# Fourteen modulation blocks of layer two computed in layer one's router part

## What was changed

Blocks 0 to 13 of layer two's modulation are loaded and computed inside layer one, between the end of its output projection and its experts: eight units while the first token tile is turned for `h2T` (in place of 22 filler matmuls), twenty more in five jobs `xr0` to `xr4` around the router, and their columns in `xc0` and `xc1`. Their loads go to places in `R1`, in the mixers' buffers and in the ring. Layer two has no blocks at its start; blocks 14 to 23 take the first ten positions among its projections, and the last six positions, beside the two attentions, are empty. The tables of units, jobs and banks are made for each layer apart. The change also shares out the norms anew: GpSimd's affine step is gone, VectorE normalises the first tile of the mixers, ScalarE takes the sums of the first two tiles at the experts' end, and the first tile's scaled expert rows are added during the last expert's gate and up products.

```diff
+EARLY_BLOCKS = 14
+EARLY_UNITS = ADA_UNITS * EARLY_BLOCKS
+EARLY_ROUND, EARLY_LOADS = 8, 8
+EARLY_JOBS = (EARLY_UNITS - EARLY_ROUND) // 4
...
-def stages():
-    blocks = iter(range(ADA_FIRST, ADA_BLOCKS))
+def stages(layer):
+    first = EARLY_BLOCKS if layer else ADA_FIRST
+    blocks = iter(list(range(first, ADA_BLOCKS)) + [None] * (first - ADA_FIRST))
     def block():
         n = next(blocks)
-        return [ada(n)] + ([mod(n - 1)] if n > ADA_FIRST else [])
-
-    s = [ada(n) for n in range(ADA_FIRST)] + [mod(n) for n in range(ADA_FIRST)] + [
+        if n is None:
+            return []
+        return [ada(n)] + ([mod(n - 1)] if n > first else [])
+
+    s = [] if layer else [ada(n) for n in range(ADA_FIRST)] + [mod(n) for n in range(ADA_FIRST)]
+    s += [
...
-          ("h2T", [], [f"h2T{d}" for d in range(DT)]),
-          ("rt", [], ["rt"]),
+          ("h2T", [], [f"h2T{d}" for d in range(DT)])]
+    s += [] if layer else [("xr0", [], ["xr0"]), ("xr1", [], ["xr1"])]
+    s += [("rt", [], ["rt"])] + ([] if layer else [("xc0", [], ["xc0"])]) + [
           ("rl", [], ["rl"]),
           ("hb", [], [f"hb{t}{h}" for t in range(NT) for h in range(2)]),
           ("cn", [], ["cn"])]
+    s += [] if layer else [(f"xr{i}", [], [f"xr{i}"]) for i in range(2, EARLY_JOBS)] + [
+        ("xc1", [], ["xc1"])]
     return s
...
+        early_place = [pair(R1, 3072), pair(R1, 5120), pair(mixers, 7168), pair(mixers, 9216), ring_pair(4), pair(mixers, 0),
+                       ring_pair(0), pair(mixers, 2048), pair(mixers, 4096), pair(R1, 5120), pair(mixers, 9216),
+                       pair(mixers, 0), ring_pair(0), pair(mixers, 2048)]
...
+        early_rows = [GR[:, 2048:3072], mixers[:, 11264:11776]] + [prm[:, 400 + 512 * i:912 + 512 * i] for i in range(EARLY_JOBS - 1)]
...
+            def load_early(i):
+
+                sp.dma_start(early_place[i], units_ada[1, 2 * i:2 * i + 2].rearrange("u p c -> p u c")).then_inc(
+                    early_loaded[i % EARLY_LOADS], 16)
...
+                if l == 0:
+                    sp.wait_ge(filled[bank("oD2")], filling(l, "oD2"))
+                    load_early(0)
+                    load_early(1)
+                    sp.wait_ge(outs_stored, nth(l, outs_stored, 6 * 16))
+                    load_early(2)
+                    sp.wait_ge(filled[bank("br73")], filling(l, "br73"))
+                    load_early(3)
+                    sp.wait_ge(out_used, nth(l, out_used, 2))
+                    load_early(4)
+                    sp.wait_ge(out_used, nth(l, out_used, 4))
+                    load_early(5)
+                    job = f"out{NT - 1}1"
+                    sp.wait_ge(filled[bank(job)], filling(l, job))
+                    load_early(6)
+                    load_early(7)
+                    for i in range(EARLY_LOADS, EARLY_BLOCKS):
+                        if i < EARLY_LOADS + 3:
+                            sp.wait_ge(early_used, {8: 2, 9: 4, 10: 8}[i])
+                        elif i == EARLY_LOADS + 3:
+                            sp.wait_ge(filled[bank("xr0")], filling(l, "xr0"))
+                        else:
+                            sp.wait_ge(filled[bank("xr1")], filling(l, "xr1"))
+                        load_early(i)
...
+                        if l == 0:
+                            sp.wait_ge(filled[bank("xr0")], filling(l, "xr0"))
...
+                def early_modulation(i, o):
+
+                    pe.wait_ge(early_loaded[i // 2 % EARLY_LOADS], 16 * (i // 2 // EARLY_LOADS + 1))
+                    settle(pe)
+                    w = early_place[i // 2][:, i % 2, :].rearrange("p (a b) -> p a b", a=DT)
+                    for k in range(DT):
+                        r = slice(GROUP * (k % GROUPS), GROUP * (k % GROUPS + 1))
+                        last = mm(o[r, :], condS[:, k, :], w[:, k, :], start=k < GROUPS, stop=k >= DT - GROUPS,
+                                  skip_group_check=True)
+                    return last
...
-                    if name in FILL_STAGE:
+                for name, us, js in now[0].stages:
+                    if name in FILL_STAGE and (l or name not in ("rt", "cn")):
...
-                            if name == "h2T" and t == 0:
+                            if name == "h2T" and t == 0 and l == 0:
+                                for n in range(EARLY_ROUND):
+                                    early_modulation(n, psum[:, n, TOK:512]).then_inc(early_used, 1)
+                                pe.wait_ge(early_rows_ready, 1)
+                            elif t == 0 and l:
                                 fill(js[0], FILL_TILE, slice(TOK, 512), free=False)
+                    elif name == "xc0":
+                        pe.wait_ge(drained[bank(name)], draining(l, name))
+                        early_columns(name, 0, early_rows[0]).then_inc(filled[bank(name)], 1)
+                    elif name[:2] == "xr":
+                        pe.wait_ge(drained[bank(name)], draining(l, name))
+                        for n in range(4):
+                            i = early_modulation(EARLY_ROUND + 4 * int(name[2:]) + n,
+                                                 psum[:, bank(name), n * P:(n + 1) * P])
+                        i.then_inc(filled[bank(name)], 1)
+                    elif name == "xc1":
+                        pe.wait_ge(drained[bank(name)], draining(l, name))
+                        for n in range(EARLY_JOBS):
+                            pe.wait_ge(early_rows_ready, 2 + n)
+                            i = early_columns(name, 4 * n, early_rows[1 + n])
+                        i.then_inc(filled[bank(name)], 1)
...
-                def affine(t, rows, turn):
-
-                    pool.wait_ge(centred_ready, nth(l, centred_ready, turn))
-                    nc.gpsimd.tensor_tensor(X[:, t, :], X[:, t, :], rows[:, 0, :], ALU.mult)
-                    pool.drain()
-                    nc.gpsimd.tensor_tensor(X[:, t, :], X[:, t, :], rows[:, 1, :], ALU.add)
-                    pool.drain().then_inc(affine_ready, 1)
-
-                pool.wait_ge(lnr_ready, nth(l, lnr_ready, 16))
-                affine(0, lnr, 1)
...
+            def statistics(t):
+
+                act.wait_ge(sum_ready, nth(l, sum_ready, t + 1))
+                F(xn1[:, t, :], X[:, t, :], ACT.Copy, scale=-1.0 / D, accum_out=nmean[:, t, 0:1])
                 act.drain()
-                F(nmean[:, t, 1:2], nmean[:, t, 0:1], ACT.Identity, scale=rstd[:, t:t + 1])
+                v = mv[:, t, 1:2]
+                F(xn1[:, t, :], X[:, t, :], ACT.Square, bias=nmean[:, t, 0:1], accum_out=v)
                 act.drain()
-                F(X[:, t, :], X[:, t, :], ACT.Identity, scale=rstd[:, t:t + 1], bias=nmean[:, t, 1:2])
-                act.drain().then_inc(centred_ready, 1)
+                F(v, v, ACT.Copy, scale=1.0 / D, bias=LN_EPS)
+                act.drain()
+                rsqrt(t, t + 1, None).then_inc(rstd_ready, 1)
...
             def norms_of_mixers():
                 load_ln_exp()
-                centre(0)
+                rsqrt(0, 1, next_var()).then_inc(rstd_ready, 1)
+                plain_norm(xn2, 0, next_var(), own_sums=True)
                 rsqrt(1, 2, next_var()).then_inc(rstd_ready, 1)
-                plain_norm(xn2, 0, nth(l, affine_ready, 1), own_sums=True, made=affine_ready)
                 rsqrt(2, 3, next_var()).then_inc(rstd_ready, 1)
+                if l == 0:
+                    act.wait_ge(early_used, EARLY_ROUND)
+                    F(early_rows[0].rearrange("p (a b) -> p a b", a=EARLY_ROUND), psum[:, :, TOK:512], ACT.Copy)
+                    act.drain().then_inc(early_rows_ready, 1)
                 plain_norm(xn2, 1, next_var(), own_sums=True)
                 plain_norm(xn2, 2, next_var())
...
             def norms_of_experts():
                 load_ln_exp()
-                rsqrt(0, 1, next_var()).then_inc(rstd_ready, 1)
-                centre(1)
+                statistics(0)
+                statistics(1)
+                rsqrt(2, 3, next_var()).then_inc(rstd_ready, 1)
                 if l < DEPTH - 1:
                     plain_norm(xn1, 0, next_var(), own_sums=True)
-                rsqrt(2, 3, next_var()).then_inc(rstd_ready, 1)
-                if l < DEPTH - 1:
-                    plain_norm(xn1, 1, nth(l, affine_ready, 2), own_sums=True, made=affine_ready)
+                    plain_norm(xn1, 1, next_var())
                     plain_norm(xn1, 2, next_var())
...
+                    if r == LAST and t == 0:
+                        scale_back(0)
...
             def update_of_mixers(js):
                 scaled_sum(js, g1bc, 0)
-                variance(0, 0, negative=True)
+                variance(0, 0)
+                norm_rows(0, lnr)
+                dve.sem_inc(var_ready, 1)
                 scaled_sum(js, g1bc, 1)
                 variance(1, 1)
                 scaled_sum(js, g1bc, 2)
...
             def update_of_experts():
-                last_sum(0)
```

(155 more changed lines are left out.)

113 lines of the change are left out of this document (68 added, 45 removed).

## The program it belongs to

```python
def modulated_input(x, mod):
    s1, sc1, g1, s2, sc2, g2 = jnp.split(mod, 6, axis=-1)
    h = layer_norm(x) * (1.0 + sc1) + s1
    return h, (g1, s2, sc2, g2)
...
    x = layer_norm(ALPHA * x + g1 * (merged @ p['w_out']), p['ln1_g'], p['ln1_b'])
    h2 = layer_norm(x) * (1.0 + sc2) + s2
    return layer_norm(ALPHA * x + g2 * moe(h2, p), p['ln2_g'], p['ln2_b'])
```

## Baseline

| | before |
|---|---|
| median of 3 runs | 1632.87 us (1631.54 to 1633.96) |
| profiled execution | 1630.18 us |
| its span | 1628.4 us |
| mean granted TensorE clock | 0.949 |
| TensorE (PE) busy | 1479.8 us, 91% |
| VectorE (DVE) busy | 873.2 us, 54% |
| ScalarE (ACT) busy | 704.0 us, 43% |
| GpSimd (POOL) busy | 137.7 us, 8% |
| DMA, mean | 181 GB/s, 295.05 MB |

### Its profile

How to read it: one execution, slowest core, us unless ns; L and a number is a source line. 1 busy time by engine, 2 the same in 40 slices (tenths; PEclk the granted TensorE clock), 3 DMA queues, 4 the chain that set the end, 5 groups by cost and what they waited for, 6 DMA issues and landing times.

```text
span 1628.4 us, 25393 instructions
## 1 busy us (share of the span) xinstructions
PE 1479.8 (91%) x9116; PEld 1219.1 (75%) x9116; DVE 873.2 (54%) x1526; ACT 704.0 (43%) x1139; POOL 137.7 (8%) x167
## 2 busy tenths in 40 slices
PE   5999998989999689999969999988999997899985
PEld 3879897777888577776659798976878975777763
DVE  1763454353534557677657445453443357577766
ACT  3453425352224544566353535254512246456652
POOL 0001300000000121110210101000000001201012
PEclk7899998999999899999969999989999998999998
DMA  9423654332335058999583143424223340889982
GB/s 335 176 82 129 240 204 153 117 112 79 114 128 179 2 210 290 331 350 357 197 314 104 65 167 109 156 99 156 90 101 102 125 157 1 301 314 353 341 315 91
DMA packets 81756, 295.05 MB, mean 181 GB/s; under 512 B 10824, under 2 KB 11128, under 8 KB 80224
## 3 DMA queue, kind: packets, MB, share of 16 engines
q1 hardware_dynamic: 66528, 236.79, 41.0%
q0 software_dynamic: 15104, 56.65, 9.5%
HBM read 266.48 MB, written 29.61 MB: 182 GB/s over the span
## 4 chain that ended last, share of the span: by engine, by line
PE 68%; DVE 12%; DMA 8%; ACT 5%; issue 3%; DVEq 2%; ACTq 1%; POOLq 1%; SPq 0%; PEldq 0%
PE psum L979 6%; PE psum L980 6%; PE psum L981 6%; PE psum L1368 5%; PE psum L1490 4%; PE psum L1492 4%; PE psum L1491 4%; DMA ring<-units_in 3%; PE psum L1013 3%; DMA ring<-units_ada 3%; PE psum L1483 2%; DVE ring_lo L2390 2%; PE psum L1528 2%; PE psum L998 2%; PE psum L1058 2%
## 5 line engine op out<-in xcount | busy, mean ns | idle before, releaser
L2390 DVE TENSOR_TENSOR ring_lo<-ring,u_hi 128x1024 fp32r<-128x1024 f32 x116 | 142.2, 1225 | 327.7 <-ACTq L1903 324.3
L979 PE MATMUL psum<-x_hi,u_hi 128*128 128x384 f32 x736 | 261.7, 356 | 16.9 <-DVEq L2392 5.5
L980 PE MATMUL psum<-x_lo,u_hi 128*128 128x384 f32 x736 | 253.0, 344 | 0.0
L981 PE MATMUL psum<-x_hi,ring_lo 128*128 128x384 f32 x736 | 252.8, 344 | 0.0
L1902 ACT ACTIVATE u_hi<-ring 128x1024 fp32r<-128x1024 f32 x116 | 122.7, 1058 | 286.2 <-DMA ring<-units_in 242.7
L979 PEld LDWEIGHTS psum<-x_hi,u_hi 128*128 128x128 f32 x736 | 143.7, 195 | 31.6 <-issue 13.0
L980 PEld LDWEIGHTS psum<-x_lo,u_hi 128*128 128x128 f32 x736 | 143.7, 195 | 1.3
L981 PEld LDWEIGHTS psum<-x_hi,ring_lo 128*128 128x128 f32 x736 | 143.2, 195 | 0.0
L2282 DVE TENSOR_TENSOR ring_lo<-ring,w_hi 128x1024 fp32r<-128x1024 f32 x92 | 112.8, 1226 | 37.8 <-ACTq L1806 29.9
L1805 ACT ACTIVATE w_hi<-ring 128x1024 fp32r<-128x1024 f32 x92 | 97.5, 1060 | 54.9 <-DMA ring<-units_moe 41.6
L1058 PE MATMUL psum<-ring,condS 128*32 128x128 f32 x1536 | 65.7, 312 | 29.5 <-DMA ring<-units_ada 18.0
(11 more groups left out here) (418 smaller groups left out, 2942.9 us busy)
## 6 DMA issues: line engine op xcount, KB each, us to landing
ring<-units_moe SPq DMA_DIRECT2D x126, 512.0 KB, 7.0
ring<-units_in SPq DMA_DIRECT2D x116, 512.0 KB, 3.5
ring<-units_ada SPq DMA_DIRECT2D x96, 512.0 KB, 5.0
R<-units_moe SPq DMA_DIRECT2D x66, 512.0 KB, 6.7
ring<-units_br SPq DMA_DIRECT2D x32, 320.0 KB, 2.9
ring<-units_out SPq DMA_DIRECT2D x16, 512.0 KB, 3.5
rows_by_slot<-cst POOLq DMA_DIRECT2D x14, 512.0 KB, 11.4
GR<-rows_by_slot POOLq DMA_DIRECT2D x14, 512.0 KB, 5.1
```

Source lines behind the costliest of these rows:

```text
L979: mm(o, hi[:, c], x_hi[:, k, :], start=k == 0, stop=False)
L980: mm(o, hi[:, c], x_lo[:, k, :], start=False, stop=False)
L981: i = mm(o, lo[:, c], x_hi[:, k, :], start=False, stop=k == DT - 1)
L2390: V.tensor_tensor(ring_lo[:, slot_of(u), :], ring[:, slot_of(u), :, :].rearrange("p a b -> p (a b)"), u_hi[:, n % 2, :].bitcast(F32), ALU. ...
```

## Expected

The prediction took the norms to become the limit at the layers' boundary once the modulation left it. Its terms, -18 - 6 - 5 - 2 + 3 = -28 us, gave 1605 us, range 1597 to 1618.

## Measured

Run time went down by 1.1%.

The changed kernel takes 1612.49 us in the median (1606.79 to 1617.91) against 1632.2 us before; the ratio is 0.9889 with a 95% interval of 0.9861 to 0.9916, so 14 to 23 us faster. The profiled execution took 1616.19 us, its span is 1614.4 us, 14.0 us shorter than before; the medians differ by 19.7 us.

A forecast was written before the change was run, and what follows sets the result against it.

The forecast's parts named there:

- The boundary: Between the layers, with the modulation gone the norms become the limit; 15 us saved plus some 3 us, so 18 us.
- the distance behind the last norm: At the layers' boundary, the projections enter the chain 8.7 us behind the last norm, at 841.4 us.
- the new sharing of the norms: At the layers' boundary, sharing the norms anew ends them some 3 us sooner than 832.7 us.
- The late attention: Layer two's late attention, which six modulation blocks leave: 6 us gained.
- some blocks filled waits: I count 6: In the late attention, some blocks filled waits, so 6 us of at most 11 were counted as gain.
- The 11: Six blocks of the late attention at about 1.9 us each, 11 us in all if TensorE always bounds there.
- Layer one's router part: In layer one's router part, 14 blocks (15 us of matmuls) enter a partly idle TensorE stretch; 3 us lost.
- should delay it by some 3 us: In layer one, the two jobs ahead of the router's product delay that product by some 3 us.
- The early addition of the first tile's rows: At the kernel's end, VectorE starts one addition sooner; part of a 5 us gain, not sized alone.
- the end's -5: At the kernel's end, VectorE loses a variance's wait and GpSimd's detour and starts one addition sooner: 5 us gained.
- the second router's norms: The norms at the second router, done without GpSimd: 2 us gained.
- The way that I named to a slower kernel: Early loads and jobs delay the first expert load 20 us, boundary clock lost, attention gains nothing: about 1640 us; slower 0.04.

## Afterwards

### Why the prediction was right in its total, and where its terms were wrong

The kernel became faster mainly because two stretches of layer two lost work that stood on their chains: 13.5 us at the start of layer two, where eight modulation blocks stood between the last norm and the first projections, and 14.5 us in its mixers, where six blocks stood beside the attentions. With eight early blocks instead of fourteen, the stage from the last norm of layer one to the output projection of layer two took 490.9 us, against 505.2 before and 477.2 in the changed kernel, so the boundary gave 14.3 us of it and the six blocks 13.7. Layer one's experts gave 14.7 us back: so much longer became the stage from the cast of the experts' order to the last norm of layer one. The forecast was 1605 us (1597 to 1618), the median 1612.49: inside the range, but by errors that cancelled. The stages of the profiled executions add up to -13.6 us, the forecast's terms to -28; the medians differ by 19.7.

- **The boundary, forecast at -18: 13.5 us.** The mechanism was right: the norms took over as the limit. The term that was mis-sized is the distance behind the last norm: 8.7 us were forecast to the place where the chain enters the projections, and it took 13.0 (24.0 before). ScalarE and VectorE now round and split the first two weight units (847.27 to 851.03 us) between the last norm and the turned tiles; before, they did so while TensorE was still at the last columns and transposes. A further 2.5 us came in the first projections. I also expected the new sharing of the norms to end them 3 us sooner; from the last expert product to the last norm it took 19.3 instead of 20.0 us. ScalarE now takes the sums of two tiles, but VectorE's three normalisations stand in a row behind the last sum.
- **The late attention, forecast at -6: 14.5 us.** The step that failed is "some blocks filled waits: I count 6", out of 11 at most. The 11 were about right for TensorE's own time: beside the attention the six blocks' matmuls took 6.5 us and their column matmuls 3.6. None of it filled waits; TensorE was idle 4.0 us less without the blocks, which the forecast had put at nothing. Before, a gate unit's load took 5.3 us in the median beside the modulation's, through the same four places, and 3.4 us without them; one of 6.32 us was followed by 4.78 us in which TensorE stood idle. Running the six blocks' matmuls twice (5.3 us more) lengthened the stage by 4.2 us, so their TensorE time does count. The price of a block was right by luck: the row read as a block, 1.08 us with 16 records, is one unit, half a block, at a granted clock of 0.50 (1.2 GHz); beside the attention, a whole block (32 records) took 1.01 to 1.05 us.
- **Layer one's router part, forecast at +3: 14.7 us.** The step that failed is that the two jobs ahead of the router's product "should delay it by some 3 us". They delayed nothing: the order's cast came at 582.44 us against 582.68. Nor did the early loads hold up the experts' first load, issued at 583.69 us against 583.93. The price fell behind the cast, where I had put none. TensorE's first expert product came 11.1 us later (19.4 against 8.3 us behind the cast): jobs `xr2` to `xr4` and the columns first, then the filler of 9.81 us, which before ran inside a wait. The forecast counted the blocks' matmuls (15 us; measured 15.1) but not their column matmuls, 7.1 us. The experts carried the delay to the layer's end: ScalarE's first activation for the last expert came 10.1 us later than before (803.46 against 793.33 us). Without the filler the first product came 7.5 us sooner, but that activation only 2.5 to 4 us, in part because the first products then ran at a granted clock of 0.52 for 4.6 us (near the lower level, 1.2 GHz); with the filler ahead of them they ran at 1.00.
- **The early addition of the first tile's rows, forecast as a gain within the end's -5: a loss of 4 to 5 us in layer one, nothing in layer two.** The scaling waits on ScalarE for a gather, 4.3 us, with two activations of the gate behind it. Put back behind the gate, layer one's stage was 3.6 us shorter (its part behind the first of the gate's activations 5.3 us) and layer two's end not longer. The gather was late because layer two's loads, which the change lets start sooner, ran beside it: with the 1304 KB of parameters, which SyncE issues, loaded later, the gather, which GpSimd issues, landed after 5.45 us instead of 8.69. The Trainium skill (DMA: Bandwidth & Descriptors, "Issuing engines are not separate DMA queues") says that transfers started by ScalarE, SyncE or GpSimd run on the same 16 DMA engines and interleave; the two landing times agree. Without the filler and with the late addition together the kernel took 1603.56 us.
- **The kernel's end, forecast at -5: -0.4, and the second router's norms, forecast at -2: +0.3.** GpSimd's step ran beside VectorE's and ended 1.1 us before it: it held VectorE's last operation up by 1.9 us, but the end did not wait for its result. Without it VectorE has one more normalisation (2.6 us) behind the last sum, which ate most of the 3.6 us by which that sum now comes sooner: from TensorE's last product to VectorE's last write it took 12.2 instead of 13.3 us.

The way that I named to a slower kernel (the early jobs running into the experts) did come true by 11 us, but the gains at the boundary and in the attention outweighed it. The new sharing of the norms was not undone by itself in any run, so what it gives is read from the traces alone.

### What to carry to other kernels

Work moved into a "free" stretch meets what already fills it: fillers that cost nothing inside a wait cost time once real work fills that wait (here 7.5 us at the first product, some 3 us at the layer's end), so they have to go, or shrink, with the move. Work in one load queue of few places can cost twice, by its own time (here 10.1 us) and by the loads of others that it holds back (here up to 4.0 us of idle time); look in the chain for its neighbours' loads before counting such work as free. When a stage ends early, look at which loads then start early, and what they run beside.

### What the runs showed of the hardware that I had not expected

A GpSimd addition holds a VectorE operation up: before the change the last normalisation of the kernel took 3.20 us beside a GpSimd addition, the same operation 1.29 us shortly ahead of it and 1.28 us in the changed kernel, which has no such GpSimd step. VectorE's timeline before:

```profile
1613.43 1.29 DVE L2208 SCALAR_TENSOR_TENSOR X<-X,rstd,R 128x1024 f32<-128x1024 f32 x1
...
1621.81 3.20 DVE L2208 SCALAR_TENSOR_TENSOR X<-X,rstd,R 128x1024 f32<-128x1024 f32 x1
```

and GpSimd's:

```profile
1621.17 2.76 POOL L1643 TENSOR_TENSOR X<-X,R 128x1024 f32<-128x1024 f32 x1 [4.25 <-issue]
```

The GpSimd operation ends at 1623.93 us, and 1.08 us later VectorE's. At the layers' boundary the same pair shows the same: 3.22 us, ending 1.08 us behind GpSimd's. The Trainium skill (SBUF — State Buffer, "SBUF: two separate sides") says that a VectorE operation with two inputs from SBUF and a GpSimd operation that reads SBUF exclude each other for a whole instruction; the times agree, to 0.2 us of the operation's own 1.28.

The time of a stage varies between executions: to the cast of the expert order, layer one took between 576.5 and 583.4 us in five kernels that are alike up to there. That is more than one of the costs above, and the reason why stages were compared and not totals alone. The experts' stage of layer one varies as well: in two kernels that are alike to its end it took 258.0 and 254.4 us, so that 3 us in a single stage show nothing by themselves. The cause was not looked into.
